# A fused token scaling, the first weight chunk split by two other engines, and filter layers moved ahead of the first piece

**Trace summary.** The page is one execution under the profiler, slowest core; times in us unless marked ns, Lnnn a source line. Parts: engine busy times, 40 slices in busy tenths (PEclk is TensorE's granted clock), DMA queues, the critical chain, the costliest instruction groups (busy, mean ns, idle before and its releaser), DMA issues.

```text
span 659.1 us, 6472 instructions; the slowest of 8 cores (647.5 to 659.1 us)
## 1 busy us (share of the span) xinstructions
PE 561.8 (85%) x2464; PEld 400.4 (61%) x2464; DVE 428.3 (65%) x599; ACT 226.8 (34%) x252; POOL 224.2 (34%) x113
## 2 busy tenths in 40 slices
PE   1363795998999999979997679989999686999997
PEld 0132574776676888849877625546458465777775
DVE  4597578598555049333599998871316975766673
ACT  3502322113111030043321004433447365766761
POOL 0023042232022343100577780017055630555442
PEclk9975898999999999999997779989999786999999
DMA  8990711003303121458840229998769876999900
GB/s 235 331 348 7 225 71 64 1 0 128 128 0 128 41 88 65 191 192 264 341 156 38 68 106 312 343 340 316 267 202 304 327 252 271 333 334 336 378 9 32
DMA packets 21120, 124.73 MB, mean 189 GB/s; under 512 B 2145, under 2 KB 4321, under 8 KB 7266
## 3 DMA queue, kind: packets, MB, share of 16 engines
q1 hardware_dynamic: 19072, 119.05, 51.9%
q10 hardware_dynamic: 2018, 5.28, 2.9%
HBM read 123.80 MB, written 0.52 MB: 189 GB/s over the span
## 4 chain that ended last, share of the span: by engine, by line
PE 46%; DVE 23%; issue 5%; DMA 5%; ACT 4%; DVEq 0%; ACTq 0%
PE ps L713 9%; PE ps L715 8%; PE ps L714 8%; PE ps L787 7%; DMA raw<-in_w 5%; ACT raw_hi L1060 3%; DVE raw_lo L1684 3%; DVE acca L1586 3%; PE ps L834 3%; DVE mrg L1703 2%; PE ps L903 2%; PE ps L613 2%; PE ps L879 2%; DVE pa L1583 2%; DVE own_t L1558 1%
## 5 line engine op out<-in xcount | busy, mean ns | idle before, releaser
L605 POOL TENSOR_TENSOR raw_lo<-raw,raw_hi 128x2048 fp32r<-128x2048 f32 x14 | 69.1, 4933 | 79.0 <-ACT raw_hi L1060 79.0
L1684 DVE TENSOR_TENSOR raw_lo<-raw,raw_hi 128x2048 fp32r<-128x2048 f32 x27 | 75.6, 2800 | 26.9 <-ACT raw_hi L1060 26.8
L1060 ACT ACTIVATE raw_hi<-raw 128x2048 fp32r<-128x2048 f32 x41 | 78.4, 1913 | 31.6 <-PE ps L715 31.6
L787 PE MATMUL ps<-raw,ho 128*128 128x512 f32 x144 | 70.6, 636 | 11.3 <-DVE own_t L1559 6.0
L713 PE MATMUL ps<-h_hi,whi 128*128 128x512 f32 x128 | 54.9, 429 | 15.6 <-DVE h_lo L1370 15.6
L552 POOL TENSOR_TENSOR zero<-zero 128x1 f32<-128x1 f32 x16 | 3.8, 240 | 180.0 <-PE ps L715 135.2
L834 PEld LDWEIGHTS ps<-ho,raw 128*128 128x128 f32 x384 | 52.7, 211 | 13.6 <-issue 13.6
L834 PE MATMUL ps<-ho,raw 128*128 128x130 f32 (+1 forms) x384 | 53.8, 304 | 8.2 <-DVE own_t L1559 7.0
L787 PEld LDWEIGHTS ps<-raw,ho 128*128 128x128 f32 x144 | 27.8, 202 | 50.2 <-issue 39.3
L715 PE MATMUL ps<-h_hi,wlo 128*128 128x512 f32 x128 | 51.5, 403 | 0.0
L714 PE MATMUL ps<-h_lo,whi 128*128 128x512 f32 x128 | 51.3, 401 | 0.0
(11 more groups left out here) (260 smaller groups left out, 1122.1 us busy)
## 6 DMA issues: line engine op xcount, KB each, us to landing
raw<-in_w SPq DMA_DIRECT2D x99, 1024.0 KB, 8.7
mod_w<-in_w SPq DMA_DIRECT2D x8, 1024.0 KB, 28.1
xr<-in_xc SPq DMA_DIRECT2D x8, 512.0 KB, 13.1
a_b<-in_bias ACTq DMA_DIRECT2D x8, 320.0 KB, 8.8
xr<-in_xc SPq DMA_DIRECT2D x1, 1024.0 KB, 12.2
modr<-in_gbias ACTq DMA_DIRECT2D x1, 1024.0 KB, 15.8
ho<-in_xc SPq DMA_DIRECT2D x1, 632.0 KB, 14.8
xo_t<-in_xown ACTq DMA_DIRECT2D x1, 512.0 KB, 11.5
```

Of the source, the lines that this page charges most:

```text
L605: nc.gpsimd.tensor_tensor(raw_lo[SLOT[WHERE[kind, i]]][:, :], place[:, :], hi_place(kind, i)[:, :].bitcast(F32), ALU.subtract).then_inc(s_ ...
L787: mm = mmul(o, x[:, k0 + k, :], place[:, k * width:(k + 1) * width], start=start and k == 0, stop=stop and k == n - 1)
L1060: return nc.scalar.activation(o, i, f, **kw)
L1684: tt(raw_lo[SLOT[WHERE[kind, i]]][:, :], place[:, :], hi_place(kind, i)[:, :].bitcast(F32), ALU.subtract).then_inc(s_lod, 1)
```

**Old kernel.**

| | us |
|---|---|
| median of 3 runs | 661.73 (660.51 to 670.36) |
| the profiled execution, device time | 661.0 |
| its span on the slowest core (core 7) | 659.1 |
| spans of the 8 cores | 647.5 to 659.1 |
| TensorE matmul busy on core 7 | 561.8 (85%) |
| VectorE busy | 428.3 (65%) |
| ScalarE busy | 226.8 (34%) |
| GpSimd busy | 224.2 (34%) |

**Task.**

```python
mx = silu(c) @ w_mod + b_mod                       # six modulation vectors; sh1 and sc1 are used first
hx = rmsnorm(x, g_norm1) * (1 + sc1) + sh1         # all latent tokens
hc = rmsnorm(ctx, g_norm1) * (1 + csc1) + csh1     # context tokens, with the modulation from c_ctx
px = hx @ w_in                                     # q, k, v, hyena, conformer, gates

# the hyena filter: a small MLP over positions, with sin between the layers
h = sin(freq * (z @ w1 + b1)); h = sin(freq * (h @ w2 + b2)); h = sin(freq * (h @ w3 + b3))
filt = (h @ w4) * window                           # then a long convolution with u = x1 * v
x0, x1, v = split(dwconv(px_hyena, conv_h), 3)
y = x0 * (conv(x1 * v, filt) + skip * x1 * v)
```

**Patch.**

1. VectorE's two passes over the 8 tiles (times `rstd`, then times `aff`) become one `scalar_tensor_tensor` per tile (`scaled(k)`). Tiles 0 to 4 are scaled ahead of the first `h_lo`, tiles 5 to 7 between `h_lo` of tiles 3 and 4.
2. Parts 0 and 1 of the first weight chunk are split by ScalarE (`piece_hi`) and VectorE (`piece_lo`) instead of GpSimd, which begins with part 2.
3. Filter layer 1 runs on TensorE ahead of the token sum, and layer 2 right after `mod_columns(0)`; their results go to PSUM banks 0 and 4 (`FILTER_BANK`). The range reduction is cut in two: `take_argument(n)` reads PSUM, `reduce_argument(n)` does the rest. `sin(0)` comes after the third square instead of the fifth, `sin(1)` between `row_out(0)` and `row_out(1)`.
4. In piece 0, `mod_rows(6)`, `mod_rows(7)` and `mod_columns(3)` come at tiles 1, 2 and 3 instead of 2, 4 and 4.
5. `token_sums` comes after piece 1 instead of piece 2; `filter_direction` after `conv3(0)` instead of `conv3(1)`; the rest of the `rstd2` chain (mean, root, refinement, `token_scale`) comes one piece earlier; GpSimd does its affine step after `split(3)` instead of `split(4)`.

```diff
--- before.py
+++ after.py
@@ -545,10 +545,7 @@
             def split(s):
                 place = arrived(pool, *([("u", s // 2), ("kv", (s - 8) // 2)][s >= 8]))
                 part = place[:, s % 2 * 1024:(s % 2 + 1) * 1024]
-                if s >= 2:
-                    pool.wait_ge(*parts_read(s - 2))
-                else:
-                    pool.wait_ge(s_used, 2)
+                pool.wait_ge(*parts_read(s - 2))
                 nc.gpsimd.tensor_tensor(zero[:, 1:2], zero[:, 0:1], zero[:, 0:1], ALU.add)
                 nc.gpsimd.tensor_scalar(whi[:, s % 2, :], part, 1.0, 0.0, ALU.mult, ALU.add).then_inc(s_hi, 1)
                 pool.wait_ge(s_hi, s + 1)
@@ -556,13 +553,14 @@
                                         ALU.subtract).then_inc(s_split, 1)
 
 
-            for s in range(5):
+            pool.wait_ge(s_split, 2)
+            for s in range(2, 4):
                 split(s)
             pool.wait_ge(s_cy, 1)
             for k in range(KT):
                 nc.gpsimd.tensor_scalar(xr[:, k, T:TC], xr[:, k, T:TC], aff[:, k, 1:2], mod[:, k, 1:2], ALU.mult,
                                         ALU.add).then_inc(s_ct, 1)
-            for s in range(5, 16):
+            for s in range(4, 16):
                 split(s)
 
             order = list(range(1, NBLK)) + [0, NBLK]
@@ -620,10 +618,11 @@
                     wt = f_sb[p, FH + 64 * i:FH + 64 * i + (P if i == 2 else 64)]
                     for c0, c1 in ((0, HALF), (HALF, FH)):
                         if i < 2:
-                            mm = mmul(ps[64 * half:64 * half + 64, 4 * HALF + c0:4 * HALF + c1], wt, rhs[p, c0:c1],
+                            o = FILTER_BANK[i] * HALF
+                            mm = mmul(ps[64 * half:64 * half + 64, o + c0:o + c1], wt, rhs[p, c0:c1],
                                       start=True, stop=True, tile_position=(64 * half, 64 * half))
                         else:
-                            o = (4 + 2 * half) * HALF
+                            o = FILTER_BANK[2 + half] * HALF
                             mm = mmul(ps[:, o + c0:o + c1], wt, rhs[p, c0:c1], start=True, stop=True)
                 mm.then_inc(s_fmm, 1)
 
@@ -652,6 +651,8 @@
 
             pe.wait_ge(s_filt, 16)
             filter_layer(0, f_sb, 33)
+            pe.wait_ge(s_fsin, 1)
+            filter_layer(1, f_h, 64)
             pe.wait_ge(s_mats, 16)
             pe.wait_ge(s_fred, 1)
             pe.wait_ge(s_ss, KT)
@@ -663,12 +664,12 @@
             mod_rows(1)
             mod_rows(2)
             mod_columns(0)
+            pe.wait_ge(s_fsin, 2)
+            pe.wait_ge(s_nv, 1)
+            pe.wait_ge(s_r0, 1)
+            filter_layer(2, f_h, 64)
             mod_rows(3)
             mod_columns(1)
-            pe.wait_ge(s_fsin, 1)
-            pe.wait_ge(s_nv, 1)
-            pe.wait_ge(s_r0, 1)
-            filter_layer(1, f_h, 64)
             mod_rows(4)
             mod_rows(5)
             mod_columns(2)
@@ -676,7 +677,6 @@
             def token_sums():
 
                 pe.wait_ge(s_sq2, 1)
-                pe.wait_ge(s_fred, 3)
                 for k in range(KT):
                     mm = mmul(bank(7)[:, 0:NT - T], ones, sq2[:, k, :], start=k == 0, stop=k == KT - 1)
                 mm.then_inc(s_sum, 1)
@@ -720,16 +720,13 @@
                     pe.wait_ge(s_cv, s - 1)
                 for k in range(KT):
                     if s == 0:
-                        if k in (2, 4):
-                            mod_rows(5 + k // 2)
-                        if k == 4:
+                        if k in (1, 2):
+                            mod_rows(5 + k)
+                        if k == 3:
                             mod_columns(3)
                         pe.wait_ge(s_hlo, k + 1)
                     if s == 1 and k == 0:
                         pe.wait_ge(s_mod, 3)
-                    if s == 1 and k == 6:
-                        pe.wait_ge(s_fsin, 2)
-                        filter_layer(2, f_h, 64)
                     if k == 4 and s >= 5:
                         lag_block(2 * s - 7)
                     for half in range(2):
@@ -743,7 +740,7 @@
                     pe.wait_ge(s_fh, 1)
                 if s >= 2:
                     lag_block(s - 2 if s < 5 else 2 * s - 6)
-                if s == 2:
+                if s == 1:
                     token_sums()
                 if s == 6:
                     late_columns(0)
@@ -1091,27 +1088,38 @@
                 if k >= 2:
                     act.wait_ge(s_ss, k - 1)
                 func(sq[:, k % 2, :], xr[:, k, 0:T], ACT.Square).then_inc(s_sq, 1)
-                if k == 4:
+                if k == 2:
                     sin(0)
             for o, i in ((dl[:, :], deltas), (skip_row[:, :], skip), (w4_sb[:, :], w4)):
                 act.dma_start(o, i).then_inc(s_const, 16)
             act.wait_ge(s_nv, 1)
             rsqrt(rstd[:, :], bank(4, width=T), D).then_inc(s_r0, 1)
-            for g in range(3):
-                row_out(g)
+
+            def piece_hi(s):
+
+                part = arrived(act, "u", 0)[:, s * 1024:(s + 1) * 1024]
+                copy(whi[:, s, :], part).then_inc(s_hi, 1)
+
+            row_out(0)
+            sin(1)
+            row_out(1)
+            row_out(2)
+            piece_hi(0)
             act.wait_ge(s_mod, 2)
             for k in range(KT):
                 if k == 4:
+                    piece_hi(1)
                     row_out(3)
                     act.wait_ge(s_mod, 3)
                 act.wait_ge(s_xn, k + 1)
                 func(h_hi[:, k, 0:T], xr[:, k, 0:T], ACT.Identity, bias=mod[:, k, 0:1]).then_inc(s_hh, 1)
-            sin(1)
             act.wait_ge(s_xc, 16)
             act.wait_ge(s_xo, 16)
             func(sq2[:, :, 0:C], xr[:, :, T:TC], ACT.Square)
             func(sq2[:, :, C:NT - T], ho[:, :, :], ACT.Square).then_inc(s_sq2, 1)
             sin(2)
+            act.wait_ge(s_nv, 2)
+            rsqrt(rstd2[:, :], bank(7)[:, 0:NT - T], D).then_inc(s_r0, 1)
 
 
             for b in range(NBLK + 2):
@@ -1121,9 +1129,6 @@
                     else:
                         act.wait_ge(s_const, 48)
                     func(tapwin[:, :], dl[:, :], ACT.Exp, scale=vcol("lag", b)).then_inc(s_twin, 1)
-                if b == 0:
-                    act.wait_ge(s_nv, 2)
-                    rsqrt(rstd2[:, :], bank(7)[:, 0:NT - T], D).then_inc(s_r0, 1)
                 if b:
                     act.wait_ge(s_kd, b)
                     copy(kspec[:, b - 1, :, :], bank(6, 2)).then_inc(s_kdev, 1)
@@ -1310,22 +1315,27 @@
             p1 = 6.28125
             p2 = float(np.float32(np.round((2 * np.pi - p1) * 2 ** 21) / 2 ** 21))
             p3 = float(np.float32(2 * np.pi - p1 - p2))
-            def reduce_argument(n):
+            def take_argument(n):
                 width = NLAG if n == 2 else FH
                 a, k = f_a[:, 0:width], f_k[:, 0:width]
                 dve.wait_ge(s_fmm, n + 1)
                 if n:
                     dve.wait_ge(s_fsin, n)
                 for b in range(width // FH):
-                    own.mark(ts(f_a[:, b * FH:(b + 1) * FH], bank(4 + 2 * b, width=FH), vcol("fb", n), vcol("freq"),
-                                ALU.add, ALU.mult))
+                    own.mark(ts(f_a[:, b * FH:(b + 1) * FH], bank(FILTER_BANK[n + b], width=FH), vcol("fb", n),
+                                vcol("freq"), ALU.add, ALU.mult))
                 own.wait()
                 own.done(ts(k, a, float(1 / (2 * np.pi)), magic, ALU.mult, ALU.add))
                 own.done(ts(k, k, magic, None, ALU.subtract))
+
+            def reduce_argument(n):
+                width = NLAG if n == 2 else FH
+                a, k = f_a[:, 0:width], f_k[:, 0:width]
                 for part in (p1, p2, p3):
                     own.done(stt(out=a, in0=k, scalar=-part, in1=a, op0=ALU.mult, op1=ALU.add))
                 ts(a, a, 3.1415925, -3.1415925, ALU.min, ALU.max).then_inc(s_fred, 1)
 
+            take_argument(0)
             reduce_argument(0)
 
             for k in range(KT):
@@ -1337,13 +1347,14 @@
                 dve.wait_ge(s_ss, k + 1)
 
 
+            take_argument(1)
+            reduce_argument(1)
             dve.wait_ge(s_sum, 1)
             mean_eps(nv[:, :], bank(4, width=T), D).then_inc(s_nv, 1)
             dve.wait_ge(s_nv, 1)
             dve.wait_ge(s_r0, 1)
             own.done(refine(rstd[:, :], nv[:, :], nt[:, :]))
-            for k in range(KT):
-                own.mark(tt(xr[:, k, 0:T], xr[:, k, 0:T], rstd[:, :], ALU.mult))
+            take_argument(2)
 
             def mod_take(g, n, k0):
 
@@ -1359,16 +1370,34 @@
                           op0=ALU.add, op1=ALU.mult)
             ins.then_inc(s_mod, 1)
             dve.wait_ge(s_mod, 1)
-            for k in range(KT):
-                ts(xr[:, k, 0:T], xr[:, k, 0:T], aff[:, k, 0:1], None, ALU.mult).then_inc(s_xn, 1)
-            dve.wait_ge(s_xn, KT)
+
+            def scaled(k):
+
```

(25 more changed lines are left out.)

**Forecast.** VectorE's chain was taken to set the start of piece 0, with TensorE waiting for `h_lo` and `f_h`. Gains 10.9 + 1.3 + 6.7 + 1.1 + 1.2 = 21.2 us gave 639.8, predicted as 640; range 634 to 648.

**After the run.** Change in run time: -3.6%.

The changed kernel takes 635.77 us (median of 4 runs, 634.59 to 638.79) against 661.12 us of the kernel before in the same session. The ratio is 0.9635, with a 95% interval from 0.9586 to 0.9684, that is 21 to 27 us less. The predicted 640 us and 21.2 us less were a little too cautious; the time lies inside the range of 634 to 648.

What follows compares the result with a forecast made beforehand.

Steps and rivals of the forecast that it cites:

- The start of piece 0: First product of piece 0 at 51.2 us instead of 59.8; gain taken as 8.8 us, bounds 7.5 and 10.
- The +0.8 for layer 1's range reduction: On VectorE between the squares and `nv`, ahead of the token mean: 0.8 us left open, bounds 0 and 4.8.
- Layer 2's argument ahead of the scaling: On VectorE between `rstd` and the scaling: four instructions, 3.3 us, after 1.0 us of waiting for TensorE.
- Scaling, first chunk: Ahead of piece 0: five fused products at 1.22 us, 6.1 us in all; splitting the first chunk costs nothing.
- Inside piece 0: Tile 4 at 64.5 us instead of 74.86; 10.9 us gained up to here, 2.1 of it within the piece.
- Filter layer, the wait for `f_h`, taps and sums: Gains on TensorE: layer 2 out of piece 1 1.3 us, wait after piece 2 6.7, first taps 1.1, token sums 1.2.
- the 98 to 101 named as a sign: Piece 3 on TensorE was to start at 98 to 101 us in the changed profile.
- The lead carried to the end: From the taps after piece 3 on, the gain of 21.2 us is kept at full value to the end.
- Rival B: Late in the kernel the weight stream takes back half the gain: 650 to 652 us; chance 0.07.
- Rival A: The head gives less, piece 0's start staying tied to a chain taken as covered: 645 to 649 us; chance 0.10.
- rival C: Slower: a denser first half lowers TensorE's granted clock, up to 671 us; chance 0.03.
- the sign named for C: TensorE's clock falls below 1.00 in stretches that had 1.00; the prediction would then be wrong.

Runs made afterwards that it cites:

- the head alone: The kernel before with parts 1, 2 and 4 alone, filter layers and token sums where they were; median 660.33 us beside 673.47 for the kernel before.

**Why the prediction came out as it did.**

**The start of piece 0 (8.8 us).** Right within 0.4: the first product comes 8.4 us earlier on average, 58.5 to 50.1. Several terms were off and cancelled, which is luck in part. The +0.8 for layer 1's range reduction was 0, since the earlier sine let the sum of squares end sooner (24.99 against 25.79), and `nv` starts at 29.68 against 29.79. With 0.4 less of waiting for layer 2 the scaling started at 40.61, where I had 41.9. The one wait that I did not have in the sum, VectorE's 0.95 us for the columns of group 2, took most of that back. I had set them at 47.1 from the row of before; TensorE was slower there than I assumed (1.87 us for the columns at the lower clock, 1.05 before). The working came to 51.2 for the first product and the sum went on from 51.0; the difference is inside the rounding to 8.8.

**Layer 2's argument ahead of the scaling.** Right: 3.3 us, after a wait of 0.58 where I had 1.0. Layer 2 took 1.30 us, the lower of the two values that I weighed. ScalarE's timeline, core 6:

```profile
32.55 1.28 ACT L1057 ACT_TABLE_LOAD   x1
33.84 0.68 ACT L1057 ACTIVATE f_h<-f_a 128x576 f32<-128x576 f32 x1
```

The load of the sine's table follows the row copy at once and the sine starts 1.29 us behind it. The Trainium skill ("ScalarE: Activation LUTs", What ACT_TABLE_LOAD costs) adds a drain of about the same size to the load; the trace shows no such delay, and the measurement decides. The 1.4 us that the start would have lost by that rule were not lost.

**Scaling, first chunk.** Right: 6.07 us for five, the two `lo` parts and `hi` parts hidden. GpSimd's absence had no term of its own and was inside the 1.22 us that I took for a product: putting GpSimd back costs 3.0 us of M, or 2.4 without the late start of the scaling on two cores.

**Inside piece 0 (2.1 us).** This is the term that was mis-sized. It gave 4.3 us on average. I left tiles 4 to 7 near their old length and named 1.5 us more, if the clock stayed up, as a bound, of which I took 0.5. It stayed up, with a wait ahead of tile 4 of 1.41 us and not 2.89: from tile 4 to piece 1 it is 5.6 us on average, where it was 7.4. The old length on core 7 runs from 74.86 to this line:

```profile
82.07 0.39 PE L713 MATMUL ps<-h_hi,whi 128*128 128x512 f32 x1
```

The way from the first product to tile 4 is 2.4 us shorter, 0.8 more than the sum had. From P to M, the gain is 14.8 us on average, where the sum had 12.4. The experiment with the rows at tiles 2 and 4 shows the clock's share from the other side: there the clock falls, tiles 4 to 7 take 1.8 us longer, and products in the gap bring that back.

**Filter layer, the wait for `f_h`, taps and sums (1.3, 6.7, 1.1, 1.2).** Right: from the start of piece 1 to that of piece 3 they gave 10.5 us on average, beside 10.3 in the sum. The wait is gone here and stands at the same 6.7 us in the kernel with the head alone; the sums take 5.73 us instead of 6.96, the 1.2 that I took. Piece 3 starts at 97.11 on core 6 and between 94.4 and 97.5 on all, ahead of the 98 to 101 named as a sign; that is the 2 us of piece 0 again.

**The lead carried to the end.** Right, but the test that the prediction gave for it was weak. Core 3's lead over core 7 grew from 3.8 to 11.5 us; yet cores 5 and 6 of the same profile start the own-token step within 0.4 us of each other (142.8 and 142.4) and the last output line at 654.1 and 644.4, so cores end 10 us apart without any lead. What bears the claim is the average over eight cores: from M to E there are 504.6 us after and 507.1 before; over all the kernels above it is 503.6 to 508.3 us, while M itself runs from 115.8 to 142.2. Rival B, the weight stream taking the lead back, falls with that. Rival A falls with the start. Of rival C there is the reverse: cores 0 and 1 had a mean clock of 0.91 before and have 0.96 now. From M to the last output line these two need 8.3 us less than before on average, and the three other pairs of neighbouring cores between 0.6 us more and 1.2 less. So nearly all of the 2.5 us by which the second part is shorter lies on these two cores and goes together with this clock, which is no part of the forecast. No run here shows why the clock differed, so it stays open. In small, the sign named for C did show: the columns of group 2 had run at the higher level and now ran at the lower (1.05 and 1.87 us). The clock of the late stages came pair by pair. In one late stretch of the kernel before, first core 0, then core 2, of the same die:

```profile
600.00:605.00 5.00, 5.00 (x21) 4.14 (x20) 1.99 (x2) 2.54 (x4) 4.59 (x1) 0.81 0.99 341
...
600.00:605.00 5.00, 5.00 (x25) 4.11 (x24) 2.41 (x3) 2.70 (x4) 4.72 (x1) 1.00 1.00 349
```

Core 0 is granted 0.81 and core 2 1.00, so the limit of a whole die, which the prediction set beside core 0's 0.79, is not what this trace shows.

On the other chips the ratio was lower (0.9448 against 0.9635) because the kernel before was slower there. The clocks of its runs are on record: in 172 of 232 readings of one core the mean clock was below 0.94 and the core took 659 us or more; in the other 60, at about 0.94, it took 647 to 660 us, as in the first session (647.5 to 659.1). So the lower ratio goes with the clock, and M is the fairer measure. Why the clock was lower there, and whether the change has a part in it, is open.

**What to carry to other kernels.**

Find the engine that ends last ahead of a stall, and add up its instructions one by one: VectorE's chain, TensorE's rows and the order of the rest gave this result to 2 us of 23 before it ran. Count a gap on TensorE twice, once for itself and once for the clock behind it, and look first at small pieces of its own work that it does too late. A chain that hangs on an instruction inside a loop moves with the loop; speeding up what is ahead of it doesn't shorten the wait behind it.

**What the runs showed of the hardware.**

- TensorE's granted clock fell to 0.50 in a gap of 2.92 us ahead of tile 4 and not in one of 1.41 us at the same place. Small products in the gap held it at 1.00, and the four tiles behind it took 5.6 us instead of 7.4.
- VectorE and GpSimd slow each other. Beside a GpSimd split, `h_lo` products that read two tensors took 2.1 us instead of 1.2 (8.50 against 4.87 for four), one-tensor products 1.39 instead of 0.68, and GpSimd's rounding of 1024 columns 2.08 instead of 1.04.
- Loading a function table between two ScalarE instructions took 1.29 us from the start of the load to the start of the next instruction, no more.
- A lowered mean clock came in pairs of cores (0 and 1, 2 and 3, and so on). In 89 executions of these kernels the two cores of a pair never differ by more than 0.015; the two pairs of one die differ by up to 0.106.
